# GpSimd takes a quarter of the columns of each late modulation tile in layer 0

## The edit

For tiles 64 to 159 VectorE takes columns 0 to 767, and GpSimd takes columns 768 to 1023. [...] SyncE's slot and TensorE's sums now wait for both engines. GpSimd's operations for the query and key norms, `k_power`, keep their place in the order of granules. The diff, cut to its core:

```diff
+        POOL_FROM = 768
+        def shared(n):
+            return KT * 4 <= n < ADA_GATE1
...
+        def wait_taken(eng, count):
+            wait(eng, ada_tile, count)
+            if count > 4 * KT:
+                eng.wait_ge(ada_tile_p, min(count, ADA_GATE1) - 4 * KT)
...
-            wait(sp, ada_tile, n - ADA_SLOTS + 1)
+            wait_taken(sp, n - ADA_SLOTS + 1)
...
-            dve.scalar_tensor_tensor(out=sum_, in0=w, scalar=cond[:, t:t + 1], in1=other,
+            own = slice(0, POOL_FROM if shared(n) else 2 * NC)
+            dve.scalar_tensor_tensor(out=sum_[:, own], in0=w[:, own], scalar=cond[:, t:t + 1], in1=other[:, own],
                                      op0=ALU.mult, op1=ALU.add).then_inc(ada_tile, 1)
...
-            for g in range(G0):
+            def take_part(n):
+                pool.wait_ge(ada_in[n % ADA_SLOTS], (n // ADA_SLOTS + 1) * 16)
+                t, flat = n % KT, "p s n -> p (s n)"
+                w, sum_ = ada_raw[:, n % ADA_SLOTS].rearrange(flat), ada_acc[:, n // KT % 2].rearrange(flat)
+                own = slice(POOL_FROM, 2 * NC)
+                if t:
+                    pool.wait_ge(ada_tile_p, n - 4 * KT)
+                    other = sum_
+                else:
+                    wait(pool, ada_summed, n // KT - 1)
+                    pool.wait_ge(ada_bias_in, (n // KT + 1) * 16)
+                    other = ada_bias[:].rearrange(flat)
+                pool.tensor_scalar(w[:, own], w[:, own], cond[:, t:t + 1], None, ALU.mult).then_inc(ada_scaled_p, 1)
+                pool.wait_ge(ada_scaled_p, n - 4 * KT + 1)
+                pool.tensor_tensor(sum_[:, own], w[:, own], other[:, own], ALU.add).then_inc(ada_tile_p, 1)
+
+            def k_power(g):
                 pool.wait_ge(in_evac, in0(g, 1))
...
+            powers = {43: 0, GROUP0[1] + 15: 1, GROUP0[2] + 15: 2, GROUP0[3] + 15: 3}
+            for i in range(NG0):
+                for n in TAKES0.get(i, []):
+                    if shared(n):
+                        take_part(n)
+                if i in powers:
+                    k_power(powers[i])
...
-            pe.wait_ge(ada_tile, k * KT + KT)
+            wait_taken(pe, k * KT + KT)
```

More of the change, by code:

```diff
@@ L312, in build @@
             "xnT_act", "xnT_dve", "z_copied", "z_added", "z_ready"))
+        ada_tile_p, ada_scaled_p = (sem(n) for n in ("ada_tile_p", "ada_scaled_p"))
         c_in, conv_turned, norm_turned = (sem(n) for n in ("c_in", "conv_turned", "norm_turned"))
@@ L431, in load_ada @@
             if n % KT == 0:
-                wait(sp, ada_tile, n - KT + 1)
+                wait_taken(sp, n - KT + 1)
                 bias = ada_bias[0:1] if kind == MOD else ada_bias[0:1].rearrange("p s n -> p (s n)")
                 sp.dma_start(bias, ada_rows[layer:layer + 1, cols[0], cols[1]]).then_inc(ada_bias_in, 16)
-            wait(sp, ada_tile, n - ADA_SLOTS + 1)
+            wait_taken(sp, n - ADA_SLOTS + 1)
             dst = ada_raw[:, n % ADA_SLOTS]
@@ L476, in sp_program @@
                     sp.dma_start(gate_w[:], w_in1[:, :, 2 * QK1 + 3 * VW1:]).then_inc(gates_in, 16)
-            sp.wait_ge(ada_tile, ADA_GATE1)
+            wait_taken(sp, ADA_GATE1)
             for q in range(CHUNKS):
@@ L1352, in gate_sum @@
             first = (ADA_GATE0 if b < CHUNKS else ADA_GATE1) // KT
-            pe.wait_ge(ada_tile, (first + b % CHUNKS // 2 + 1) * KT)
+            wait_taken(pe, (first + b % CHUNKS // 2 + 1) * KT)
             op = pe.matmul(mix[bank][:], ones[:], ada_acc[:, b // 2 % 2, b % 2, :], start=True, stop=True)
```

## The computation

```python
cond = silu(c)
for layer in range(2):
    mod = cond @ ada_w[layer] + ada_b[layer]          # ada_w[layer]: 2048 x 6144
    shift, scale, gate = split(mod, 3)
    h = rms_norm(x, norm_w[layer]) * (1 + scale) + shift
    y = branch(h)                                     # in-projection, mixer, * silu(z), out-projection
    x = x + gate * y
```

## The kernel as it stood

| what | before |
|---|---|
| median of three runs | 1550.07 us (1549.78 to 1551.08) |
| the profiled execution | 1546.67 us, span 1544.9 us |
| TensorE busy | 1460.3 us, 95% of the span |
| VectorE busy | 1086.5 us, 70% |
| ScalarE busy | 745.7 us, 48% |
| GpSimd busy | 37.7 us, 2% |
| VectorE, low parts (line 763) | 585.8 us in 480 operations |
| VectorE, modulation (line 782) | 229.8 us in the 180 operations that add to the sum |

### Profiler output for the unedited kernel

The page is one execution under the profiler, slowest core; times in us unless marked ns, Lnnn a source line. Parts: engine busy times, 40 slices in busy tenths (PEclk is TensorE's granted clock), DMA queues, the critical chain, the costliest instruction groups (busy, mean ns, idle before and its releaser), DMA issues.

```text
span 1544.9 us, 20188 instructions
## 1 busy us (share of the span) xinstructions
PE 1460.3 (95%) x7359; PEld 1233.7 (80%) x7359; DVE 1086.5 (70%) x1198; ACT 745.7 (48%) x1022; POOL 37.7 (2%) x79
## 2 busy tenths in 40 slices
PE   2789999899999996899999999999999999999998
PEld 2577778788788876789889889889889889889886
DVE  5898698978889875776766556556556556556557
ACT  3454456455544546544544554554544544444452
POOL 1000010000000000000000000000000000000000
PEclk9799999999999998999999999999999999999999
DMA  8999889878989764678856656656656666566563
GB/s 290 376 375 342 286 276 340 300 274 289 316 310 335 263 199 167 231 254 268 292 182 188 187 178 182 187 177 185 181 178 188 177 181 185 176 189 180 176 190 110
DMA packets 197391, 361.49 MB, mean 234 GB/s; under 512 B 13152, under 2 KB 47288, under 8 KB 197068
## 3 DMA queue, kind: packets, MB, share of 16 engines
q1 hardware_dynamic: 196272, 359.60, 71.6%
q10 hardware_dynamic: 1056, 1.06, 0.2%
HBM read 358.51 MB, written 2.11 MB: 233 GB/s over the span
## 4 chain that ended last, share of the span: by engine, by line
PE 80%; DVE 8%; DMA 4%; issue 4%; ACT 3%; SPq 1%; POOL 0%; DVEq 0%; ACTq 0%; POOLq 0%
PE proj L1216 24%; PE proj L1218 23%; PE proj L1217 23%; DVE ada_acc L782 3%; DMA raw<-in_att_w_in 2%; PE mix L1216 1%; PE mix L1218 1%; PE mix L1217 1%; ACT w_hi L507 1%; DMA ada_raw<-in_ada_w 1%; DVE w_lo L763 1%; PE mix L1450 1%; PE mix L1346 1%; PE mix L1413 1%; DVE stream L921 1%
## 5 line engine op out<-in xcount | busy, mean ns | idle before, releaser
L763 DVE TENSOR_TENSOR w_lo<-raw,w_hi 128x1024 fp32r<-128x1024 f32 x480 | 585.8, 1222 | 402.7 <-ACT w_hi L507 399.9
L507 ACT ACTIVATE w_hi<-raw 128x1024 fp32r<-128x1024 f32 x480 | 508.0, 1062 | 723.7 <-PE proj L1218 611.6
L1216 PE MATMUL proj<-w_hi,h_hi 128*128 128x512 f32 x1216 | 486.8, 400 | 8.3 <-issue 7.2
L1218 PE MATMUL proj<-w_hi,h_lo 128*128 128x512 f32 x1216 | 476.4, 392 | 0.0
L1217 PE MATMUL proj<-w_lo,h_hi 128*128 128x512 f32 x1216 | 476.3, 392 | 0.0
L1216 PEld LDWEIGHTS proj<-w_hi,h_hi 128*128 128x128 f32 x1216 | 230.1, 189 | 59.0 <-issue 10.8
L1217 PEld LDWEIGHTS proj<-w_lo,h_hi 128*128 128x128 f32 x1216 | 230.3, 189 | 49.8 <-issue 3.3
L1218 PEld LDWEIGHTS proj<-w_hi,h_lo 128*128 128x128 f32 x1216 | 229.8, 189 | 48.7
L782 DVE SCALAR_TENSOR_TENSOR ada_acc<-ada_raw,cond,ada_acc 128x1024 f32<-128x1024 f32 x180 | 229.8, 1277 | 3.2 <-DMA ada_raw<-in_ada_w 1.3
L1216 PE MATMUL proj<-h_hi,w_hi 128*128 128x256 f32 x512 | 146.4, 286 | 3.3 <-DVE h_lo L823 3.3
L1218 PE MATMUL proj<-h_hi,w_lo 128*128 128x256 f32 x512 | 145.6, 284 | 0.0
(11 more groups left out here) (196 smaller groups left out, 1090.9 us busy)
## 6 DMA issues: line engine op xcount, KB each, us to landing
raw<-in_mlstm_w_in SPq DMA_DIRECT2D x256, 512.0 KB, 3.7
ada_raw<-in_ada_w SPq DMA_DIRECT2D x192, 512.0 KB, 6.2
raw<-in_att_w_in SPq DMA_DIRECT2D x128, 512.0 KB, 7.4
raw<-in_mlstm_w_out SPq DMA_DIRECT2D x64, 512.0 KB, 4.2
raw<-in_att_w_out SPq DMA_DIRECT2D x32, 512.0 KB, 6.5
stream<-in_x SPq DMA_DIRECT2D x1, 2048.0 KB, 9.2
ada_raw<-in_x SPq DMA_DIRECT2D x4, 512.0 KB, 6.7
out<-stream SPq DMA_DIRECT2D x4, 512.0 KB, 2.8
```

Of the source, the lines that this page charges most:

```text
L507: act.activation(w_hi[:, c % LEAD, :], raw[:, c % LEAD, :], ACT.Copy).then_inc(hi_ready, 1)
L763: dve.tensor_tensor(w_lo[:, c % LEAD, :], raw[:, c % LEAD, :], w_hi[:, c % LEAD, :].bitcast(F32), ALU.subtract).then_inc(lo_ready, 1)
L1216: pe.matmul(out_, a_hi, b_hi, start=start, stop=False, **kw)
L1218: return pe.matmul(out_, a_lo, b_hi, start=False, stop=stop, **kw)
```

## Timing with the edit

Run time went up by 0.58%.

The kernel with the change takes 1560.78 us (median of four runs, 1555.98 to 1561.5) against 1550.13 us for the kernel before on the same chip: the ratio is 1.0058, with a 95% interval of 1.0044 to 1.0071. It is slower by 10.65 us. The profiled execution was the fastest of the four, 1555.98 us, with a span of 1554.2 us. VectorE's busy time rose from 1086.5 to 1108.7 us, although it handles 24,576 columns less; GpSimd's rose from 37.7 to 290.3 us.

A forecast was written before the change was run, and what follows sets the result against it. The prediction took TensorE, with VectorE close behind, to bound 200 to 545 us. VectorE's net 53 us more made 359 us of work in 345, 14 us too much, 18 us with gaps: 1568 us, range 1542 to 1592.

The forecast's parts named there:

- What bounds the stretch: From 200 to 545 us: TensorE nearly always busy, 337.95 of 345 us, VectorE close behind with 306.34 us.
- What the change removes: 256 columns per late tile leave VectorE: 0.27 us each, 25 us over 94 tiles, little of it on the path.
- That the two engines hold each other up: On the late tiles, VectorE operations reading two SBUF tiles were claimed to wait while GpSimd reads its 256 columns.
- The size of that: Per late tile VectorE loses at least 0.83 us and gains 0.27 us: 53 us more over 94 tiles.
- How VectorE's work becomes time: From 200 to 545 us: 359 us of VectorE work in 345, 14 us too much; with some gaps left, 18 us added.
- something for gaps: Allowance for gaps left in VectorE's work from 200 to 545 us, raising the 14 us excess to 18 us.
- The other side: Engines do not hold each other up, VectorE only gets shorter: about 1543 us; faster by over 0.2% had chance 0.28.
- the clock's dip: Granted clock falling to 0.96 in the 40 us with TensorE's 4.2 us stall, worth about 1.6 us.
- No charge for TensorE's wait for GpSimd's sums: GpSimd's additions on late tiles were claimed to have slack before TensorE sums them, so nothing was charged.

## Looking back

### Why the prediction was right, and where its sizes were off

The main cause: GpSimd's reads of SBUF hold up VectorE's operations that read two tiles of SBUF, and cost VectorE more (0.48 us a tile) than the columns that it no longer has to take (0.25 us a tile). Four kernels show it. With three quarters on VectorE and nothing on GpSimd, the time was 1546.6 us, against 1549.8 us before. With GpSimd holding a tile for 2.53 us by memsets, which only write, it was 1547.27 us, against the same 1549.8 us. With GpSimd's two reading operations in their place, which is the change, it was 1560.78 us, against 1550.13 us before. With GpSimd reading constants for nobody beside a VectorE that keeps all its columns, it was 1583.09 us, against 1549.8 us.

- **What bounds the stretch.** The forecast put VectorE close behind TensorE from 200 to 545 us. That was right: TensorE's longest stall there, on VectorE's addition into the residual stream, was 4.2 us before, 6.0 us with the change, and 3.6 us with the quarter taken off VectorE and put nowhere.
- **What the change removes.** It was put at 0.27 us a tile by VectorE's own rows. With the quarter taken off VectorE and put nowhere, its modulation step went from 1275 to 1011 ns, 0.26 us, and its busy time over the span fell by 23.7 us, 0.25 us a tile.
- **That the two engines hold each other up.** This was taken from one 16-column operation of GpSimd that took 1.11 us beside VectorE and 0.22 us elsewhere, and turned round without a row for it. The runs bear it out. VectorE's subtractions that make the weights' low parts, 1219 ns before, took 1475 ns with the change, and 1222 ns with the memsets.
- **The size of that, which was off.** The forecast charged at least 0.83 us a tile for GpSimd's two operations. Measured by VectorE's busy time, the change against the kernel with the quarter put nowhere, it is 1108.7 - 1062.8 = 45.9 us over 96 tiles, 0.48 us a tile; with the reads for nobody against the kernel before, 1135.0 - 1086.5 = 48.5 us, 0.51 us a tile. Where VectorE waits, a multiplication costs it about 0.2 us (1.00 to 1.23) and an addition 0.54 us (1.22 to 1.76), together near the 0.83. But VectorE doesn't always wait: 46 of the 103 low parts from 200 to 545 us kept their 1.21 to 1.26 us, and operations with an input in PSUM lose nothing (1206 ns, 1211 before). So VectorE's busy time grew not by 53 us but by 22.2 us.
- **How VectorE's work becomes time, which was off the other way.** The forecast counted what did not fit into the stretch, 14 us, and something for gaps. With the measured growth, VectorE's 306.34 us become about 328.5 us (estimate, 306.34 + 22.2), which still fit into the 345, so by that rule next to nothing should have been lost; the kernel lost 10.65 us. The average hides that VectorE is full in places: from 280 to 320 us it was busy for 39.51 of 40 us, TensorE for 33.70 us (35.81 before), and the granted clock there went from 0.96 to 0.91. That place is not all of it: of the 6.16 us of busy time that TensorE lost from 200 to 545 us, 2.11 fall there, 1.93 before it and 2.12 behind it. The two misses took away from each other, and left 18 us where 10.65 was measured; that the sum came out this near is partly luck.
- **The other side.** If the engines did not disturb each other, the forecast had 1543 us, with TensorE's 4.2 us stall, the clock's dip and its other small idle times gone. With the memsets, where VectorE's durations were undisturbed, it was 1547.27 us: 2.5 us won instead of 7. The stall shrank only to 3.6 us, the clock from 280 to 320 us stayed at 0.96, and of TensorE's 7.05 us of idle time in the stretch 3.91 us stayed.
- **No charge for TensorE's wait for GpSimd's sums.** That was right as far as the runs show: none of TensorE's waits in the kernel after ends on GpSimd, and the same waits with a GpSimd that only writes cost nothing (1547.27 us).

VectorE's busy time and the kernel's time do not go together in a straight line. Against the kernel before, -23.7 us on VectorE gave -3.2 us; +22.2 us gave +10.65 us; +48.5 us gave +33.3 us. In the last the granted clock of the stretch from 200 to 545 us fell as well, from 1.00 to 0.96, which is about 14 us of the 33.3 (estimate, 345 x 0.04).

The Trainium skill, SBUF — State Buffer, section Who interferes with whom, states that a VectorE instruction with two SBUF inputs contends with a GpSimd instruction that reads SBUF, and not with one that only writes it. The traces agree in both halves: 1475 ns beside reads, 1222 ns beside memsets. The Trainium skill, SBUF — State Buffer, section SBUF: two separate sides, states that whichever of the two starts first has the shared ports for its whole instruction, and that the other blocks. There the measurement differs, and it decides: in the kernel after, GpSimd's 16-column power ran from 301.37 us for 3.79 us, and the rotary operation that VectorE started at 302.29 us took 1.24 us, against 1.22 us before.

### What to carry to other kernels

Before work is moved from VectorE to GpSimd to relieve VectorE, look at which of VectorE's operations beside it read two tiles of SBUF: here each late tile saved VectorE 0.25 us of busy time and cost it 0.48 us. VectorE's operations with an input in PSUM lost nothing beside GpSimd's reads (1206 ns, 1211 before), and its low parts nothing beside GpSimd's memsets (1222 ns), so those are what the two engines could share time with here. And look at what a busy engine has left in its fullest 40 us too, not only at the mean of the stretch: here VectorE was busy for 93% of the stretch and for 39.51 us of those 40.

### What the runs showed of the hardware that was not expected

- GpSimd is held up more than VectorE. In the kernel with the change its multiplication of 256 columns takes 0.92 us at the shortest and 2.78 us at the longest, its addition 0.73 to 1.82 us, while VectorE's low part of 1024 columns grows from 1.21 to 1.76 us at most.
- The multiplication, with one tile to read, takes GpSimd longer than the addition with two (0.92 against 0.73 us at the shortest), and yet costs VectorE less (about 0.2 against 0.54 us). What VectorE loses does not go by how long GpSimd's operation lasts: beside the 16-column power of 3.79 us the rotary operation lost 0.02 us.
